# Attention's last product with the values stationary, in pairs of output halves, and a transpose back

### What is the reference?

```python
def sliding_window_sink_attention(q, k, v, sinks):
    ...
    kk = with_prev(k)
    vv = with_prev(v)
    scores = jnp.einsum('bnqgrd,bnkgd->bngrqk', qb, kk).astype(jnp.float32) * (dh ** -0.5)
    ...
    p = jax.nn.softmax(jnp.concatenate([scores, sink], axis=-1), axis=-1)[..., :-1]
    o = jnp.einsum('bngrqk,bnkgd->bnqgrd', p.astype(v.dtype), vv)
    return o.reshape(bsz, seq, hq * dh)
```

### What does the change do?

The product with the values swaps its sides. Before, each head's transposed probabilities were stationary, and 64 columns of values moved: eight matmuls for 4 heads and 2 halves of the window. Now the 64 columns of values of one key/value head are stationary, and the 256 columns of transposed probabilities of its two query heads move: four matmuls, whose outputs stand transposed in rows 0 to 63 or 64 to 127 of the bank. ScalarE copies the bank to `oT`, which shares the memory of `qT`; TensorE transposes it back with two transposes, behind `transpose_x`; the DVE's division by the denominators is moved from the end of `tail` into the following `head`, behind the first evacuation of `a_xT_lo`, and `mix_ready` moves with it.

```diff
--- before.py
+++ after.py
@@ -257,9 +257,10 @@
         lrs = sb("lrs", [P, 1])
         vn = sb("vn", [P, GW])
         mix = sb("mix", [P, 3 * GW])
+        oT = qT
 
         b = [ctx.enter_context(nc.psum_tensor(f"a_bank{n}", [P, 512], F32)) for n in range(8)]
-        uses = [4, 3, 3, 3, 4, 1, 1, 3]
+        uses = [4, 3, 3, 3, 5, 1, 1, 3]
         bank = [Bank(sem(f"a_full{n}"), sem(f"a_free{n}"), uses[n]) for n in range(8)]
 
         weights_in = sem("weights_in")
@@ -273,7 +274,7 @@
         xn_ready = sem("xn_ready")
         z_ready = sem("z_ready")
         su_out, mix_out = sem("su_out"), sem("mix_out")
-        mix_ready = sem("mix_ready")
+        mix_ready, hc_mixed = sem("mix_ready"), sem("hc_mixed")
         qkT_ready = sem("qkT_ready")
         cx_ready = sem("cx_ready")
         conv_ready = sem("conv_ready")
@@ -564,6 +565,9 @@
                 if projecting:
                     act.wait_ge(su_out, t * 16 + 32)
                     evac_z(tp, 4)
+                bank[4].wait_full(act, t, 3)
+                nc.scalar.activation(oT[:], b[4][:, 0:GW].rearrange("p (c n) -> p c n", c=2), ACT.Copy)\
+                    .then_inc(bank[4].free, 1)
 
             def prologue():
                 square(0)
@@ -587,7 +591,7 @@
 
         @block.vector
         def _(dve):
-            chain = Chain(dve, dve_chain, 50)
+            chain = Chain(dve, dve_chain, 49)
 
             for k in bank:
                 dve.sem_inc(k.free, 1)
@@ -604,11 +608,13 @@
                     nc.vector.tensor_tensor(xT_lo[:, 4 * k:4 * k + 4, :], b[k][:].rearrange("p (k n) -> p k n", k=4),
                                             xT_hi[:, 4 * k:4 * k + 4, :], ALU.subtract).then_inc(bank[k].free, 1)
 
-            def head(t, j, i, projecting, norming):
+            def head(t, j, i, projecting, norming, previous=True):
                 chain.tile(t)
                 zt = z
                 if projecting:
                     evac_xT(t + 1, [0])
+                if previous:
+                    mix_attention(t - 1)
                 dve.wait_ge(z_ready, (t + 1) * len(ZCHUNKS))
                 nc.vector.tensor_tensor(gates[:], zt[:, GATES:GATES + 8], gate_b[:], ALU.add).then_inc(gates_ready, 1)
                 if projecting:
@@ -784,14 +790,17 @@
 
                 dve.wait_ge(hrs_ready, t + 1)
                 chain.done(gated)
-                mixed = chain.post(nc.vector.tensor_tensor(mx[:, GW:2 * GW].rearrange("p (h d) -> p h d", h=HEADS),
-                                                           hc[:], bc(hrs[:], DH), ALU.mult))
-                bank[4].wait_full(dve, t, 3)
-                nc.vector.tensor_tensor(mx[:, 0:GW].rearrange("p (h d) -> p h d", h=HEADS),
-                                        b[4][:, 0:GW].rearrange("p (h d) -> p h d", h=HEADS), bc(rden[:], DH),
-                                        ALU.mult).then_inc(bank[4].free, 1)
+                nc.vector.tensor_tensor(mx[:, GW:2 * GW].rearrange("p (h d) -> p h d", h=HEADS), hc[:], bc(hrs[:], DH),
+                                        ALU.mult).then_inc(hc_mixed, 1)
+
+            def mix_attention(t):
+                bank[4].wait_full(dve, t, 4)
+                nc.vector.tensor_tensor(mix[:, 0:GW].rearrange("p (e c d) -> p c e d", e=2, c=2),
+                                        b[4][:, 0:GW].rearrange("p (c e d) -> p c e d", c=2, e=2),
+                                        rden[:].rearrange("p (e c) -> p c e", c=2).unsqueeze(3)
+                                        .to_broadcast([P, 2, 2, DH]), ALU.mult).then_inc(bank[4].free, 1)
                 bank[4].wait_free(dve, t + 1, 0)
-                chain.done(mixed)
+                dve.wait_ge(hc_mixed, t + 1)
                 dve.sem_inc(mix_ready, 1)
 
             for n, (k, c, w) in enumerate(pieces):
@@ -804,7 +813,7 @@
 
             nc.vector.tensor_tensor(sgu_w[:], sgu_w[:], tri[:].unsqueeze(1).to_broadcast([P, HEADS, P]), ALU.mult)\
                 .then_inc(sgu_masked, 1)
-            n = head(0, 0, 0, True, True)
+            n = head(0, 0, 0, True, True, previous=False)
             with dve.Fori(0, TILES // 2 - 2) as i:
                 tail(i * 2, n)
                 head(i * 2 + 1, 1, i, True, True)
@@ -823,6 +832,7 @@
                 tail(t, n)
                 head(t + 1, (t + 1) % 2, (t + 1) // 2, t + 1 < TILES - 1, t + 1 < TILES - 2)
             tail(TILES - 1, n)
+            mix_attention(TILES - 1)
 
         @block.tensor
         def _(pe):
@@ -952,13 +962,18 @@
                 pe.wait_ge(va_ready, t + 1)
                 bank[3].wait_free(pe, t + 1, 0)
                 bank[4].wait_free(pe, t, 3)
-                for h in range(HEADS):
-                    for s in range(2):
-                        ins = nc.tensor.matmul(b[4][:, 64 * h:64 * h + 64], pT[:, h, s, :],
-                                               va[:, s, 64 * (h // 2):64 * (h // 2) + 64], start=s == 0, stop=s == 1)
+                for s in range(2):
+                    for e in range(2):
+                        rows = slice(64 * e, 64 * e + 64)
+                        ins = nc.tensor.matmul(b[4][rows, 0:GW], va[:, s, rows], pT[:, 2 * e:2 * e + 2, s, :],
+                                               start=s == 0, stop=s == 1)
                 ins.then_inc(bank[4].full, 1)
                 if norming:
                     transpose_x(t + 2)
+                bank[4].wait_free(pe, t, 4)
+                for c in range(2):
+                    ins = nc.tensor.transpose(b[4][:, c * P:(c + 1) * P], oT[:, c, :], ident[:])
+                ins.then_inc(bank[4].full, 1)
 
             def prologue():
                 transpose_x(0)
```

### What does the profiler show before the change?

One profiled execution on the slowest core, in us unless ns is written; L12 is line 12 of the kernel. 1 busy time (PEld: TensorE's weight loads), 2 busy tenths in 40 slices (PEclk: granted clock), 3 DMA queues, 4 the chain that ended last, 5 costly groups with the idle time before them and its releaser, 6 DMA issues. The chain is left out here.

```text
span 3741.3 us, 65911 instructions
## 1 busy us (share of the span) xinstructions
PE 3568.3 (95%) x18643; PEld 2973.5 (79%) x18644; DVE 2248.9 (60%) x4791; ACT 1345.7 (36%) x3097; POOL 1427.2 (38%) x1159
## 2 busy tenths in 40 slices
PE   7999999999996889999967999999999999999997
PEld 5888888888885777888856878887888888888886
DVE  5666666666676865666678555553446476452773
ACT  5544545445443532222222322333232233323322
POOL 1222222222221100000006666665666677666553
PEclk9999999999997999999968999999999999999999
DMA  4110100101001113333327566664657577664664
GB/s 133 34 34 22 34 27 30 34 22 34 30 26 62 37 62 124 119 121 122 124 80 247 178 204 193 201 198 131 191 173 213 168 242 223 180 190 116 194 191 118
DMA packets 171426, 454.72 MB, mean 122 GB/s; under 512 B 18080, under 2 KB 26336, under 8 KB 171104
## 3 DMA queue, kind: packets, MB, share of 16 engines
q1 hardware_dynamic: 140976, 354.45, 28.3%
q0 software_dynamic: 30400, 99.68, 11.4%
HBM read 337.12 MB, written 117.47 MB: 122 GB/s over the span
## 5 line engine op out<-in xcount | busy, mean ns | idle before, releaser
L2149 DVE CAST w_hi<-w_raw 128x2048 fp32r<-128x2048 f32 x192 | 285.0, 1484 | 621.4 <-PE e_bank L2356 617.6
L2354 PE MATMUL e_bank<-w_hi,e_xT_hi 128*128 x1520 | 611.3, 402 | 19.8 <-issue 13.2
L2355 PE MATMUL e_bank<-w_lo,e_xT_hi 128*128 x1520 | 601.3, 396 | 0.0
L2356 PE MATMUL e_bank<-w_hi,e_xT_lo 128*128 x1520 | 601.1, 395 | 0.0
L2151 DVE TENSOR_TENSOR w_lo<-w_raw,w_hi 128x2048 fp32r<-128x2048 f32 x192 | 527.1, 2745 | 6.6
L848 PE MATMUL a_bank<-a_w_hi,a_xT_hi 128*128 128x512 f32 (+1 forms) x1280 | 494.0, 386 | 15.4 <-DVE a_xT_lo L604 11.1
L850 PE MATMUL a_bank<-a_w_hi,a_xT_lo 128*128 128x512 f32 (+1 forms) x1280 | 478.0, 373 | 0.0
L849 PE MATMUL a_bank<-a_w_lo,a_xT_hi 128*128 128x512 f32 (+1 forms) x1280 | 477.7, 373 | 0.0
L2354 PEld LDWEIGHTS e_bank<-w_hi,e_xT_hi 128*128 128x128 f32 x1520 | 287.7, 189 | 89.8 <-issue 26.7
L2213 POOL DMA_INDIRECT x_dram<-ys,icol x95 | 240.2, 2529 | 308.6 <-ACTq L2302 293.5
L2356 PEld LDWEIGHTS e_bank<-w_hi,e_xT_lo 128*128 128x128 f32 x1520 | 287.2, 189 | 67.5
(11 more groups left out here) (415 smaller groups left out, 6497.6 us busy)
## 6 DMA issues: line engine op xcount, KB each, us to landing
w_raw<-in_w_gate SPq DMA_DIRECT2D x64, 1024.0 KB, 5.6
w_raw<-in_w_up SPq DMA_DIRECT2D x64, 1024.0 KB, 5.4
w_raw<-in_w_down SPq DMA_DIRECT2D x64, 1024.0 KB, 6.9
a_x<-in_x SPq DMA_DIRECT2D x32, 512.0 KB, 3.7
m_x<-in_x SPq DMA_DIRECT2D x32, 512.0 KB, 4.8
x_dram<-m_x SPq DMA_DIRECT2D x32, 512.0 KB, 2.6
xn_dram<-m_xn SPq DMA_DIRECT2D x32, 512.0 KB, 3.0
w_raw<-x_dram SPq DMA_DIRECT2D x32, 512.0 KB, 5.3
```

What stands on the lines that cost most here:

```text
L2149: V.tensor_copy(w_hi[:, part, :], raw[r][:]).then_inc(w_hi_ready, 1)
L2354: nc.tensor.matmul(out[:], lhs_hi[:, k, :], hi, start=k == 0, stop=False)
L2355: nc.tensor.matmul(out[:], lhs_hi[:, k, :], lo, start=False, stop=False)
L2356: return nc.tensor.matmul(out[:], lhs_lo[:, k, :], hi, start=False, stop=k == last)
```

### What were the times without the change?

| | |
|---|---|
| median of 3 runs | 3750.72 us (3750.51 to 3755.64) |
| the profiled execution's own time | 3743.06 us |
| its span | 3741.3 us |
| TensorE busy over the span | 3568.3 us (95%) |
| DVE busy | 2248.9 us (60%) |
| ScalarE busy | 1345.7 us (36%) |
| mean granted TensorE clock | 0.976 |

### What did the forecast say?

TensorE was taken to pace the 32 projection tiles, waiting for qk; x 0.9 us later, less 0.28 us slack, lengthens each tile 0.5 to 0.6 us, 15 us over some 30 tiles: 3765 us, range 3738 to 3778.

### Did it help?

New time over old: 1.004, so close to no change.

The changed kernel takes 3765.19 us (median of 6 runs, 3760.29 to 3770.71), the kernel before 3750.66 us in the same comparison (6 runs, 3748.5 to 3755.64). The ratio is 1.004, with a 95% interval from 1.003 to 1.005: slower by 0.4%, 14.5 us.

The account below looks back on a forecast made before the run.

Parts of the forecast that it names:

- the new product: On TensorE in the projection tiles: eight passes of 256 columns take about 1.0 us, where 16 passes took 1.73 us.
- the transposes back: On TensorE: two transposes add 0.2 us but fit under the wait that ends in L848, whose idle time is 0.21 us.
- the scaling and x: On DVE and SyncE: scaling behind the first a_xT_lo ends 0.9 us later, so x also comes 0.9 us later.
- TensorE's wait for qk: At the weight loads at L901: TensorE's 0.7 us gain turns into a longer wait there, from 15.9 us over 33 waits.
- the slack of ScalarE: At the first projection chunk's evacuation (L474), behind the square of x: only 0.28 us of slack before arow is delayed.
- the chain to qk: From the load of x through ScalarE's arow and the DVE to qk: grows by about 0.5 to 0.6 us per tile.
- the 34.7 us: In the 32 projection tiles: TensorE sets the pace, one tile in about 34.7 us.
- strongest counter-case: In the projection tiles: x lands early enough to hide; tile gains 0.6 us, kernel near 3732 us; faster by over 0.2%: 0.22.
- second mechanism: In TensorE's product: eight passes with outputs in alternate halves overlap; tile gains 0.6 us, kernel ends near 3732 us.

### Why was the prediction right, and which of its steps were not?

**The outcome and its cause.** The change makes the kernel 14.5 us slower (3765.19 against 3750.66 us), although it takes work off TensorE, because it moves the signal that the mixers' output is whole behind another DVE operation, and SyncE's load of x for a coming tile stands behind that signal. With only that load put ahead of the wait, the changed kernel took 3725.43 us, 25 us less than the kernel before; the same edit on the old kernel gave 3748.82 us, nothing. (In the profiles the touched phase is 17.5 us shorter with the early load than in the kernel before; the other 7 of the 25 us lie behind it and are not attributed.) The late x costs time in two ways: it delays arow, the row that ScalarE copies for the DVE's scan, and with it the DVE's chain to qk, for which TensorE waits; and it brings the scan next to the start of GpSimd's scaling of x, where it takes 0.88 instead of 0.48 us. With GpSimd's scaling alone held back until the scan was over, the changed kernel took 3752.39 us, so the second way is about 12.8 of the 14.5 us (13.2 of the 15.9 us in the touched phase of the profiles), and the later arow alone costs about 2 us.

**Right: what TensorE saves.** The prediction put the new product at 1.0 us against 1.73, and said that the transposes back would hide in the wait for the first a_xT_lo, the low part of the transposed x, which the DVE makes and behind which the scaling was moved. Measured: 1.01 to 1.02 us, and a_xT_lo starts 0.67 us earlier (2.34 us after the product's start instead of 3.01). The first product of the projection, behind the transposes back, starts 3.08 us after the values' product instead of 3.75, also 0.67 us earlier, so the transposes did hide.

**Right: the scaling, the load and the wait that takes the gain back.** The prediction had the scaling and x 0.9 us later. Measured in the means over 15 to 16 tiles: 0.87 us for the scaling, 0.88 us for the square of x. It named TensorE's wait for qk, which stands at the end of the DVE's chain, as the place where TensorE would stand still; that wait grew from 15.9 to 80.8 us, TensorE's idle time in a stretch of 610 us from 3.6 to 18.8 us.

**Wrong: the slack of ScalarE, and with it the size of the first way.** The slack is how much later x may come before arow comes later. The prediction took 0.28 us of slack from a single tile and had the chain to qk 0.5 to 0.6 us longer by the late x alone. In the old kernel the mean slack was 0.58 us (the square starts at 7.69 us, arow at 10.39, and from one to the other, when nothing is waited for, the changed kernel takes 2.12 us: 10.39 - 7.69 - 2.12). So with the square 0.88 us later arow came only 0.30 us later, and with GpSimd held back, where that is all that is left, the kernel lost 2.0 us, within the noise of the runs, and not 15.

**Missed: the scan.** The prediction took every DVE duration between arow and qk as given. The scan, the second operation of that chain, grew by 0.39 us in the mean. Arow +0.30 and scan +0.39 make +0.69 at qk; 0.15 us of that vanished in front of the products that read qk: their loads started 0.88 us after qk's start before (17.05 - 16.17) and 0.73 us after it now (17.59 - 16.86), a slack that the prediction did not look for. The products start 0.54 us later, inside the 0.5 to 0.6 us that the prediction gave, but by misses that cancel: 0.30 us too little slack at ScalarE and no slack at qk on one side, the scan's 0.39 us on the other. That the predicted time came within 1 us of the measured one is luck; the direction, and the late load of x as its origin, are not. The tile was also longer to begin with, 35.83 us, than the 34.7 us that the prediction said; no term of its sum used that.

**The other side.** The prediction's strongest counter-case, x landing early enough to hide, at near 3732 us, is what the early load made true: 3725.43 us, with the touched phase 17.5 us shorter, close to the 18 us that 0.6 us in some 30 tiles make. Its second mechanism, passes into alternate output halves that overlap, is not seen: eight passes of 256 columns in 1.01 us are 0.126 us each, and the projection's passes of 512 columns, which use all rows of the output, start every 0.23 us, which is 0.116 us for 256. With the scaling moved late in the old kernel, and nothing else changed, the time was 3778.98 us: the order of the DVE alone costs more than the whole change does. There the product is not shorter, and the scaling starts 1.53 us later than in the old kernel (3.61 us after the product instead of 2.08), where the whole change makes it 0.87 us.

### What carries over to other kernels?

When an operation moves behind another, follow its signal to everybody who waits for it, also to a queue that issues an unrelated load after the same wait; here an edit of where a load is issued turned a loss of 14.5 us into a gain of 25 us (17.5 us of it seen in the touched phase). Read slack as a mean over many tiles: here the square that waits for x started between 7.47 and 7.97 us after the values' product, half a microsecond apart. And when a delay moves one engine against another, look at which operations now run side by side: their durations are not constants.

### What did the runs show of the hardware?

In these kernels a DVE scan with two SBUF inputs is held up by a GpSimd operation that reads SBUF, but only near that operation's start. GpSimd's scaling of a 128x1024 fp32 tile has a recorded span of 2.85 us. In the changed kernel the scan starts 0.50 to 0.51 us after it in 29 tiles, and always ends 1.38 to 1.40 us after it, with 0.88 us of length. In the old kernel it starts 0.84 to 1.34 us after it in the same tiles: at 0.84 to 0.87 it takes 0.52 to 0.55 us and ends at 1.38 to 1.39, from 0.92 on it takes 0.48 us. In the old kernel with the scaling moved late it starts 0.44 to 0.51 us after it, takes 0.95 down to 0.88 us and ends at 1.39 in all 29. So it behaves as if it could only begin about 0.9 us after GpSimd's start (1.39 - 0.48, an estimate from these rows). With no GpSimd operation beside it, in the last two tiles and in the run with GpSimd held back, it takes 0.48 us. The DVE's next operation with two SBUF inputs, in the changed kernel L667, starts 1.94 us after GpSimd's start, inside its 2.85 us, and takes 0.35 us, the same as in the run with GpSimd held back.

The Trainium skill, "SBUF — State Buffer", section "Who interferes with whom", says that a DVE instruction with two SBUF inputs contends with a GpSimd instruction that reads SBUF, since its second input comes through the shared read interface. This case agrees: 0.88 us beside GpSimd's start, 0.48 us without it. The section "SBUF: two separate sides" of that page of the Trainium skill has the one that starts first hold the shared ports for its whole instruction, and the other blocked until then. Here the measurement differs, and it decides: the scan ends 1.39 us after the start of an operation of 2.85 us. Whether the recorded span of GpSimd is longer than its hold on the memory can't be told from these runs.
